# Joining the score bursts of a chunked two-way mixer: four bursts in place of nine

**Profiler page.** The page is one execution under the profiler, slowest core; times in us unless marked ns, Lnnn a source line. Parts: engine busy times, 40 slices in busy tenths (PEclk is TensorE's granted clock), DMA queues, the critical chain, the costliest instruction groups (busy, mean ns, idle before and its releaser), DMA issues.

```text
span 1032.7 us, 17606 instructions
## 1 busy us (share of the span) xinstructions
PE 1025.3 (99%) x7580; PEld 930.5 (90%) x7580; DVE 745.9 (72%) x891; ACT 600.2 (58%) x720; POOL 4.7 (0%) x9
## 2 busy tenths in 40 slices
PE   9999999999999999999999999999999999999998
PEld 8999877899988988888889989999999888888887
DVE  5677765676653688776568999689948988776456
ACT  6575466436344465554557996699755665555443
POOL 1000000000000000000000000000000000000000
PEclk9999999999999999999999999999999999999999
DMA  9985544744535476655565556356454566654741
GB/s 298 267 233 171 163 154 129 247 165 161 206 122 163 156 231 195 190 186 176 186 201 164 164 164 193 94 164 185 144 164 153 163 206 203 203 186 145 229 154 41
DMA packets 141469, 183.83 MB, mean 178 GB/s; under 512 B 14148, under 2 KB 92080, under 8 KB 141136
## 3 DMA queue, kind: packets, MB, share of 16 engines
q1 hardware_dynamic: 141032, 181.45, 55.4%
q10 hardware_dynamic: 360, 1.25, 0.3%
HBM read 180.40 MB, written 2.29 MB: 177 GB/s over the span
## 4 chain that ended last, share of the span: by engine, by line
PE 94%; DVE 4%; ACT 1%; issue 1%; DVEq 0%; ACTq 0%
PE ps L552 28%; PE ps L585 22%; PE ps L634 16%; PE ps L587 11%; PE ps L678 2%; PE ps L1174 2%; PE ps L582 1%; PE ps L680 1%; DVE wlo L1870 1%; PE ps L819 1%; PE ps L1039 1%; PE ps L602 1%; PE ps L918 1%; PE ps L940 1%; PE ps L790 1%
## 5 line engine op out<-in xcount | busy, mean ns | idle before, releaser
L1870 DVE TENSOR_TENSOR wlo<-raw,whi 128x2048 fp32r<-128x2048 f32 (+3 forms) x170 | 378.2, 2228 | 144.5 <-ACT whi L1234 143.8
L1234 ACT ACTIVATE whi<-raw 128x2048 fp32r<-128x2048 f32 (+1 forms) x167 | 310.5, 1864 | 86.5 <-PE ps L552 32.0
L552 PE MATMUL ps<-ha,whi 128*128 128x256 f32 x1264 | 231.5, 285 | 0.5 <-DVE gb L2468 0.5
L585 PE MATMUL ps<-ha,whi 128*128 128x512 f32 x640 | 222.7, 393 | 0.0
L552 PEld LDWEIGHTS ps<-ha,whi 128*128 128x128 f32 x1264 | 197.2, 192 | 2.6 <-DVE wlo L1870 0.8
L552 PE MATMUL ps<-ha,wlo 128*128 128x256 f32 x632 | 178.8, 283 | 0.0
L587 PE MATMUL ps<-ha,wlo 128*128 128x256 f32 x640 | 178.3, 279 | 0.0
L585 PEld LDWEIGHTS ps<-ha,whi 128*128 128x128 f32 x640 | 119.9, 187 | 27.1
L552 PEld LDWEIGHTS ps<-ha,wlo 128*128 128x128 f32 x632 | 121.1, 192 | 0.0
L587 PEld LDWEIGHTS ps<-ha,wlo 128*128 128x128 f32 x640 | 120.5, 188 | 0.1
L585 PE MATMUL ps<-pr,whi 128*128 128x512 f32 x330 | 115.3, 393 | 0.0
(11 more groups left out here) (400 smaller groups left out, 1683.6 us busy)
## 6 DMA issues: line engine op xcount, KB each, us to landing
raw<-in_w_in SPq DMA_DIRECT2D x54, 1024.0 KB, 5.3
raw<-in_w_ffn_gate SPq DMA_DIRECT2D x11, 1024.0 KB, 5.2
raw<-in_w_ffn_up SPq DMA_DIRECT2D x11, 1024.0 KB, 5.1
raw<-in_w_gate SPq DMA_DIRECT2D x11, 1024.0 KB, 5.1
raw<-in_w_up SPq DMA_DIRECT2D x11, 1024.0 KB, 5.2
raw<-in_w_xkv SPq DMA_DIRECT2D x8, 1024.0 KB, 5.0
raw<-in_w_ffn_down SPq DMA_DIRECT2D x8, 1024.0 KB, 5.0
raw<-in_w_down SPq DMA_DIRECT2D x8, 1024.0 KB, 5.2
```

The costliest lines, as they stand in the source:

```text
L552: mm = e.matmul(ps[0:width, m * T:(m + 1) * T], a[:, kk, m * width:(m + 1) * width], b[:, off + k, :], start=k == 0 and j == 0 and m % 2 = ...
L585: e.matmul(banks[s][:, at_:at_ + 512], wh[:, kk, c], H[2][:, :, k, :], start=k == 0, stop=False, skip_group_check=True)
L1234: e.activation(h, r, ACT.Copy).then_inc(*hi_done.up(n))
L1870: e.tensor_tensor(l, r, h.bitcast(F32), ALU.subtract).then_inc(*lo_done.up(n))
```

**Timings so far.**

| what | measured |
|---|---|
| time, median of 3 | 1034.8 us |
| profiled execution, span | 1032.7 us |
| TensorE matmul busy | 1025.3 us (99%) |
| VectorE busy, ScalarE busy | 745.9 us (72%), 600.2 us (58%) |
| score bursts of the first mixer | 588.5 to 642.7 us |
| score bursts of the second mixer | 696.0 to 752.1 us |
| `hi` of a unit on ScalarE, `lo` on VectorE | 1.90 us, 2.29 us |
| an exponential of half a tile on ScalarE | 0.71 to 0.78 us |
| product for Qt, one update of a sum on VectorE | 1.22 us, 0.69 us |
| one weight unit on TensorE in slots 7 to 9 (48 matmuls) | 5.75 to 5.95 us |

**Task.**

```python
def hgrn2_direction(q, k, v, logf):        # chunks of 64 in time
    def step(state, inp):
        qc, kc, vc, gc = inp
        b = jnp.cumsum(gc, axis=2)
        o_inter = einsum('bhtk,bhkv->bhtv', qc * exp(b), state)
        diff = b[:, :, :, None, :] - b[:, :, None, :, :]
        decay = exp(minimum(diff, 0.0)) * mask[:, :, None]
        scores = einsum('bhtk,bhsk,bhtsk->bhts', qc, kc, decay)
        o_intra = einsum('bhts,bhsv->bhtv', scores, vc)
        ...
o_fwd = hgrn2_direction(q, k_f, v, logf_f)
o_bwd = hgrn2_direction(q[:, ::-1], k_b[:, ::-1], v[:, ::-1], logf_b[:, ::-1])[:, ::-1]
o = rms_norm_2(o_fwd + o_bwd, norm_g) * silu(zg)
```

**Modification.** TensorE makes the scores after slots 2 (levels 0, 1, 2), 4 (levels 3, 4), 6 (levels 5, 6) and 8 (levels 7, 8) instead of one level after each of the slots 1 to 9. Level 0's keys get a tile of their own, and level 2's scores the unused half of level 0's bank. Level 8's second half goes to another bank. ScalarE now does the exponentials of a slot before the `hi` in both mixers; VectorE does `lo` first in odd slots and the level's work first in even ones, and takes the scores of a burst at the start of the slot behind it.

```diff
+    K0 = [at("k0a", [P, 4, T], F32, 184), at("k0b", [P, 4, T], F32, 192)]
@@ tensor, mix_scores
-            Q_ = q if h == 0 else Qt[b]
+            Q_, K_ = (q, K0[i]) if h == 0 else (Qt[b], Kt[b])
             if h == 128:
                 for w in range(2):
-                    e.wait_ge(*mix_taken(i, 6 + w))
+                    e.wait_ge(*(mix_taken(i, 6) if w == 0 else a_evac.on(("zv", 1)) if i == 0 else v_evac.on("bo")))
                     for m in range(4):
-                        mm = e.matmul(Sb[w][:, m * P:(m + 1) * P], Kt[b][:, m, w * P:(w + 1) * P],
+                        mm = e.matmul(S8[w][:, m * P:(m + 1) * P], Kt[b][:, m, w * P:(w + 1) * P],
                                       Q_[:, m, (1 - w) * P:(2 - w) * P], start=m == 0, stop=True, skip_group_check=True)
-            if n >= 2:
+            if n >= 3:
                 e.wait_ge(*mix_taken(i, n - 2))
-            elif i == 1:
-                e.wait_ge(*mix_taken(0, 8, n))
+            elif i == 1 and n < 2:
+                e.wait_ge(*(mix_taken(0, 7) if n else mix_taken(0, 8, 0)))
@@ tensor, mixer
-            if 1 <= t <= 9:
-                mix_scores(i, t - 1)
-            elif t == 10:
+            for n in BURSTS.get(t, ()):
+                mix_scores(i, n)
+            if t == 10:
                 mix_values(i)
+    BURSTS = {2: (0, 1, 2), 4: (3, 4), 6: (5, 6), 8: (7, 8)}
+    S8 = [Sb[0], banks[3][:, 0:512]]
+    def scores_at(n):
+        return Sb[0][:, 256:512] if n == 2 else Sb[n % 2]
@@ scalar, mix_exps
-                e.wait_ge(*pe_score.on(("mix", i, n - 2)))
+                if n > 2:
+                    e.wait_ge(*pe_score.on(("mix", i, n - 2)))
@@ scalar, mix_scores (level 0)
-                e.wait_ge(*pe_score.on(("mix", i, n)))
+                e.wait_ge(*pe_score.on(("mix", i, 2)))
@@ scalar
         def slot(u, i, t):
-            if i == 1:
-                hi(u + 2)
-                mix_exps(i, t)
-            else:
-                mix_exps(i, t)
-                hi(u + 2)
-            mix_scores(i, t - 1)
+            if t == 3:
+                mix_scores(i, 0)
+            mix_exps(i, t)
+            hi(u + 2)
@@ scalar, behind slot 8 of each mixer
+        mix_scores(0, 7)
         mix_scores(0, 8)
@@ vector, mix_exps (level 0)
-                e.tensor_tensor(Kt[0][:, :, :], kf[:, :, :], kb[:, :, :], ALU.add).then_inc(*v_mix.up(("k0", i)))
+                if i == 0:
+                    e.wait_ge(*v_mix.on(("q", 0)))
+                else:
+                    e.wait_ge(*v_stat.on("bo"))
+                e.tensor_tensor(K0[i][:, :, :], kf[:, :, :], kb[:, :, :], ALU.add).then_inc(*v_mix.up(("k0", i)))
@@ vector
+        gated_q(0)
         mix_exps(0, 0)
-        gated_q(0)
         lo(U["zv"][1][0] + 2)
         def slot(u, i, t):
-            if i == 1:
+            for n in BURSTS.get(t - 1, ()):
+                mix_scores(i, n)
+            if t % 2:
                 lo(u + 2)
                 mix_exps(i, t)
             else:
                 mix_exps(i, t)
                 lo(u + 2)
-            mix_scores(i, t - 1)
@@ vector, behind slot 8 of mixer 1
-        mix_scores(1, 8)
```

More of the change, by code:

```diff
@@ L1038, in mix_scores @@
                         k0, q0 = w * P + size * u, w * P + size * (u ^ 1 if h >= 32 else u)
-                        mm = e.matmul(Sb[b][size * u:size * (u + 1), (2 * m + w) * size:(2 * m + w + 1) * size],
-                                      Kt[b][:, m, k0:k0 + size], Q_[:, m, q0:q0 + size], start=w == 0 and m == 0,
+                        mm = e.matmul(scores_at(n)[size * u:size * (u + 1), (2 * m + w) * size:(2 * m + w + 1) * size],
+                                      K_[:, m, k0:k0 + size], Q_[:, m, q0:q0 + size], start=w == 0 and m == 0,
                                       stop=True, skip_group_check=True)
@@ L1597, in mix_scores @@
                     dst = Am[:, :, P:T].rearrange("p (m w) t -> p m w t", w=2)[:, :, w, :]
-                    src = Sb[w].rearrange("p (m t) -> p m t", m=4)
+                    src = S8[w].rearrange("p (m t) -> p m t", m=4)
                     e.wait_ge(*pe_score.on(("mix", i, n, w)))
@@ L1759, in scalar @@
         hi(U["ga1"][0][0] + 2)
+        mix_scores(1, 7)
         mix_scores(1, 8)
@@ L2358, in mix_scores @@
                 e.copy_predicated(An[:, :, :], masks[:, n - 1, :].unsqueeze(1).broadcast_to([P, 8, 32]),
-                                  blocks_of(Sb[n % 2], 32)).then_inc(*v_mix.up(("am", i, n)))
+                                  blocks_of(scores_at(n), 32)).then_inc(*v_mix.up(("am", i, n)))
         prs = [slice(0, 2), slice(2, 4)]
```

**Forecast.** TensorE, busy 99% of the span, was taken to bound the kernel. 1034.8 us plus 8.5 for the second mixer and 9.5 for the first gave 1052.8; the prediction was 1052 us, range 1044 to 1058.

**Effect.** Run time went up by 2.2%.

The changed kernel takes 1057.4 us (median of 5, 1056.0 to 1059.1) against 1034.4 us before: the ratio is 1.022, with a 95% interval of 1.0209 to 1.0231, so it is 23.0 us slower.

What follows compares the result with a forecast made beforehand.

Steps and rivals of the forecast that it cites:

- A change between long products and scores: On TensorE, each switch from a long product to a score burst and back costs 0.21 to 0.3 us; ten, 2 to 3.
- Level 2 of the second mixer: Its VectorE product would end at 709 us, so TensorE waits about 6 us there before the burst.
- The step by which the order makes it later: ScalarE's 1.9 us split follows slot 1's exponentials; VectorE's split waits for it and stays first, delaying level 2's product.
- The second mixer: Whole second mixer: +8.5 us, from one more weight unit behind level 8's burst and a later level 8 product.
- the second unit behind level 8's product: End of the second mixer: two weight units instead of one follow level 8's burst, 5.8 us more.
- a later start: Second mixer, VectorE's work up to level 8's product: a later start adds about 2.5 us.
- gaps: Second mixer: four gaps of 0.65 us where two levels follow each other on VectorE and it waits for the last exponential.
- a moved split: Second mixer: a split that moves behind level 8's product takes 2.2 us off.
- The first mixer: Whole first mixer: +9.5 us, same order with the Gelus between slots 2 and 3 on ScalarE; stalls less the saving.
- stalls of 1.5, 5, 2 and 2 us: First mixer: the stalls, of about these sizes, that were added up, less the saving, to give +9.5 us.
- Level 4's product: First mixer: pushed to about 614 us against a burst due near 609.
- The way to the other side: Whole kernel: VectorE and ScalarE run far enough ahead, only the ten changes count, 1032 us; faster was given 5%.

**Why the prediction was right.**

**The main cause, as measured.** The joined bursts want levels 2, 4, 6 and 8 in the slot that makes them. Joined bursts with the old slot orders took 1050.8 us; the new slot orders with one burst per slot took 1045.8 us; both together 1057.4, against 1034.4 before. (Both of the partial kernels keep the smaller parts of the change, level 0's own key tile, the other bank and the taking of the scores at the start of a slot, whose share was not measured alone.) In the changed kernel TensorE is idle for 16.3 us in the two mixers (before: 0.6), nearly all of it just before bursts, each of which starts 0.1 to 0.15 us behind the end of the VectorE product that it reads. With one burst per slot, and so the extra slot back, the second mixer had no wait before any even level. The end of each mixer is set by level 8's product, a chain of ScalarE and VectorE work, and then by two weight units behind its burst where there had been one: in the second mixer that product came 5.2 us later, and 7.2 us more lay behind it.

**A change between long products and scores was put at 0.21 to 0.3 us, ten at 2 to 3 us.** Right where it could be read: two levels joined without a wait took 1.52 us of TensorE against 2 x 0.88 apart, so 0.24 us each and 2.4 us for ten.

**Level 2 of the second mixer was put at 709 us against a burst wanted at about 703, a wait of 6 us.** Right: its product ended at 709.6 in the time of before (less the 12.1 us by which TensorE was late ahead of this mixer), and TensorE stood for 2.1 us before level 1 and 3.6 us before level 2, 5.7 in all. The step by which the order makes it later was right too: VectorE's split waited 2.90 us for ScalarE's, where it had waited 0.45.

**The second mixer was put at +8.5 us.** The mechanism was right, the size too small: it cost 12.4 us. The terms were 5.8 us for the second unit behind level 8's product and, for that product coming later, 2.5 for a later start plus 4 x 0.65 for gaps less 2.2 for a moved split: 2.9 us. (They add up to 8.7.) The product came 5.2 us later and 7.2 us more lay behind it. With TensorE kept busy by long matmuls whose results nobody reads, the clock at 2.4 GHz throughout, these were 4.7 and 5.6 us, and the mixer cost 10.3. So 2.1 us are the lower clock behind the waits, 1.6 of them behind level 8's burst, where the mixer's end is TensorE's own; this had no term in the sum. The step that was too small besides is the lateness of the product, 4.7 us against 2.9, in part by the gaps on VectorE. From the second mixer's slot 1 to level 8's product it waited 2.90, 0.98, 0.64, 0.83, 0.91 and 0.82 us, 7.1 in all and 6.5 more than before, where the sum had 2.5 + 4 x 0.65 = 5.1. It had left out the two waits of 0.64 and 0.91 us for ScalarE's split in slots 3 and 5. The rest of the lateness was not traced to a single step.

**The first mixer was put at +9.5 us, from stalls of 1.5, 5, 2 and 2 us less the saving.** The total was right, 9.7 us, the shares were not, so the closeness is in part luck. TensorE stood 1.7 us before level 2 (and 0.4 within it), 3.0 before level 4, not at all before level 6 and 2.0 before level 8. Level 4's product was put at 614 us and ended at 615.0 in the time of before (less 2.4 us). TensorE ran slower between them, with the granted clock down to 0.58 behind level 2's burst and 0.57 behind level 4's, and so used up time in which it would otherwise have waited. That this changes nothing in the sum is shown by the run with long matmuls: with the clock up, the first mixer cost 9.7 us again. The length of the chain to level 8's product decides: that product ended at 644.5 us in that run and at 644.6 without the long matmuls (647.0 less the 2.4 us by which that execution was late ahead of the mixers). The prediction argued so for the second mixer; here it added up stalls, and the lower clock, which it did not have, took the place of those that were missing.

**The predicted 1052 us against 1057.4 us.** The sum itself was 1052.8. The missing 5.4 us are mainly the second mixer's 3.9. The profiled execution, 1059.1 us, also holds 2.4 us from ahead of the changed code, which some executions of the kernel before have as well.

**The way to the other side, 1032 us if every operand were ready, did not come about,** and the runs show that more than operands would be needed. With the slot orders of before, the first mixer's 192 short matmuls had theirs in time, and TensorE still stopped for 4.54 us, three matmuls before the end, and went on 1.2 us behind the end of a packet of instructions. With level 0's 64 matmuls taken out of that burst the stop was 0.29 us and the kernel took 1046.0 us in place of 1050.8. In the changed kernel the same stop is there, 0.43 us long; the wait for level 2's product covers the rest.

**What to carry to other kernels.**

Before work is joined into fewer and larger bursts, write down for each operand when it ends and when the joined burst wants it: 2.4 us of saved changes were paid with one slot of slack, and the bursts fell on a chain of two other engines that had no idle time left. Where such a chain sets the end, price the change at the chain's last product plus what now stands behind it; a stall, or a lower clock, ahead of it is largely taken up by a shorter wait later on. Many very short matmuls in a row are not free even with all operands ready. Here bursts of 64 of them never ran out of instructions; of the twelve undivided bursts of 128, with the long bursts of repeated matmuls left aside, one was broken for 0.29 us and one was followed by a stop of 2.05 us; 192 in a row met a stop of 4.54 us.

**What the runs showed of the hardware.**

Instructions can run out. A matmul of 32 columns starts every 9 ns here (64 in 0.57 us), so a packet of 16 KB of instructions, about 125 matmuls with their weight loads, lasts 1.1 us. After 189 such matmuls TensorE stopped for 4.54 us, and in the second mixer of a kernel with bursts repeated several times for 1.8 to 4.8 us after every 128. These stops ended 1.2 to 1.6 us behind the end of an instruction packet. The packet shares the DMA engines with the weights: the two longest of these stops had them 85% and 80% busy with weights right up to the packet, and stops of 1.80 and 2.17 us had idle queues ahead of it. That the packet waits behind the weights is likely from this order in time, but was not tried.

TensorE's granted clock fell to 1.2 GHz around waits of 1.7 to 3.6 us, for most of a stretch of 4 us at three places and of 11 us at a fourth (means of 0.58, 0.57, 0.57 and 0.53), and stayed at 2.4 GHz when matmuls with unread results filled most of that time. It didn't fall at every wait: behind the 2.0 us before level 8 of the first mixer it was 1.00. The Trainium skill, "TensorE: Matmul & The Clock Gate", Part 1, puts it so that activity releases the throttle; the run with the long matmuls agrees, its mean clock being 1.000 against 0.990. Repeated 32-column bursts with their stops did not help: with them the mean was 0.980.
